# The first norm of a two-layer step, computed by halves of the features

**Trace summary.** One profiled execution on the slowest core, in us unless ns is written; L12 is line 12 of the kernel. 1 busy time (PEld: TensorE's weight loads), 2 busy tenths in 40 slices (PEclk: granted clock), 3 DMA queues, 4 the chain that ended last, 5 costly groups with the idle time before them and its releaser, 6 DMA issues. The chain is left out here.

```text
span 2019.2 us, 35092 instructions
## 1 busy us (share of the span) xinstructions
PE 1995.1 (99%) x14624; PEld 1898.5 (94%) x14624; DVE 1158.5 (57%) x1814; ACT 851.8 (42%) x1155; POOL 183.2 (9%) x217
## 2 busy tenths in 40 slices
PE   6999999999999999999999999999999999999998
PEld 3879999999998999999989898999999999999998
DVE  5525566774446674646465455767735467646463
ACT  4124444665224244434431354456642333526252
POOL 0001120000032100000220011100000410000004
PEclk9999999999999999999999999999999999999999
DMA  9523243222253232323712314422222622322222
GB/s 362 188 75 108 91 160 97 77 82 86 83 210 145 84 123 87 136 84 126 275 64 69 110 65 145 130 85 81 82 83 84 250 69 84 105 70 99 84 90 105
DMA packets 79067, 233.91 MB, mean 116 GB/s; under 512 B 7376, under 2 KB 27856, under 8 KB 78544
## 3 DMA queue, kind: packets, MB, share of 16 engines
q1 hardware_dynamic: 57312, 206.99, 29.4%
q10 hardware_dynamic: 21616, 24.93, 3.8%
HBM read 219.80 MB, written 12.09 MB: 115 GB/s over the span
## 5 line engine op out<-in xcount | busy, mean ns | idle before, releaser
L1737 PE MATMUL acc<-h_hi,weight_h 128*128 128x288 f32 x1920 | 567.4, 298 | 0.0
L1737 PE MATMUL acc<-h_hi,weight_l 128*128 128x288 f32 x1920 | 560.3, 295 | 0.0
L1737 PE MATMUL acc<-h_lo,weight_h 128*128 128x288 f32 x1920 | 560.2, 294 | 0.0
L505 ACT ACTIVATE weight_h<-raw 128x1024 fp32r<-128x1024 f32 x188 | 199.2, 1060 | 609.9 <-PE acc L1737 513.1
L1737 PE MATMUL acc<-b_hi,weight_l 128*128 128x288 f32 x1520 | 429.5, 295 | 0.0
L1737 PE MATMUL acc<-b_hi,weight_h 128*128 128x288 f32 x1520 | 429.5, 295 | 0.0
L1737 PEld LDWEIGHTS acc<-h_hi,weight_h 128*128 128x128 f32 x1920 | 358.7, 188 | 5.3 <-issue 3.4
L1737 PEld LDWEIGHTS acc<-h_lo,weight_h 128*128 128x128 f32 x1920 | 358.5, 188 | 0.8
L1737 PEld LDWEIGHTS acc<-h_hi,weight_l 128*128 128x128 f32 x1920 | 358.4, 188 | 0.0
L1737 PE MATMUL acc<-b_lo,weight_h 128*128 128x288 f32 x1264 | 356.5, 294 | 0.0
L1068 DVE TENSOR_TENSOR weight_l<-raw,weight_h 128x1024 fp32r<-128x1024 f32 x176 | 227.3, 1292 | 224.1 <-ACT weight_h L505 223.6
(11 more groups left out here) (295 smaller groups left out, 3128.2 us busy)
## 6 DMA issues: line engine op xcount, KB each, us to landing
raw<-stream SPq DMA_DIRECT2D x290, 512.0 KB, 3.5
ada_raw<-ada_in SPq DMA_DIRECT2D x48, 512.0 KB, 6.4
first_raw<-ada_in SPq DMA_DIRECT2D x36, 512.0 KB, 14.5
s_s<-state_in ACTq DMA_DIRECT2D x8, 1024.0 KB, 6.8
ret_s_out<-s_s ACTq DMA_DIRECT2D x8, 1024.0 KB, 4.4
two_raw<-ada_in SPq DMA_DIRECT2D x12, 512.0 KB, 11.0
tables<-const_in SPq DMA_DIRECT2D x2, 1246.0 KB, 13.1
x<-x_in ACTq DMA_DIRECT2D x1, 2304.0 KB, 13.2
```

Of the source, the lines that this page charges most:

```text
L505: A(weight_h[:, j % 2, :], raw[:, (j + 2) % 4, :], ACT.Copy).then_inc(h_split, 1)
L1737: last = M(acc[j % 2][:, half, 0:HALF], w, r[:, k, half * HALF:(half + 1) * HALF], start=(k == order[0] and n == 0), stop=(k == order[-1] ...
```

**Timings so far.**

| | us |
|---|---|
| median of 3 runs | 2022.48 |
| the runs | 2020.64 to 2023.28 |
| the profiled execution's own time | 2021.04 |
| its span, first to last instruction | 2019.2 |
| TensorE busy | 1995.1 (99% of the span) |
| VectorE busy | 1158.5 (57%) |
| ScalarE busy | 851.8 (42%) |

**Computes.**

```python
ada = jax.nn.silu(c) @ w_ada[l] + b_ada[l]
sh1, sc1, gt1, sh2, sc2, gt2 = jnp.split(ada[:, None, :], 6, axis=-1)
h = rmsnorm(x, norm1_g[l]) * (1.0 + sc1) + sh1
z = h @ w_in        # q, k, v, gates, recurrence, ...
...
x = x + gt1 * mix
h2 = rmsnorm(x, norm2_g[l]) * (1.0 + sc2) + sh2
x = x + gt2 * (jnp.square(jax.nn.relu(h2 @ w_mlp1[l])) @ w_mlp2[l])
```

**Patch.** Pair 0 is now shift and scale of the first 512 features, pair 1 shift and scale of the other 512: the host orders the first layer's conditioning weights so, and `add_bias` writes the pair to the two places. The norm is made in two halves of four feature tiles. VectorE multiplies x by 1/std alone; ScalarE applies scale and shift in one instruction, twice for each tile: once rounded into h_hi and once, in place, into tmp, from which VectorE takes the low part. The first two weight tiles are multiplied by K halves: the first four K steps before pair 1 is turned, the other four behind it. Group 3 is loaded into free weight slots instead of the space of h_lo, and is multiplied inside the first pair. The mean of squares stands in the middle of group 0 instead of group 1, and the spreading of 1/std ahead of the turn of pair 0. The transfers on ScalarE's queue stay as they are; the mean now waits for the constants by a semaphore of its own.

```diff
+GAINS_A, SCALED_A, HIGH_A, SUM_A, HIGH_B = range(1, 6)
...
+        early_raw = first_raw[0:3] + [[place(f"early_raw{q}", [128, 1024], F32, offs[home] + slot * 4096)
+                                       for q, (home, slot) in enumerate((("weight_h", 2), ("weight_h", 3), ("weight_l", 2), ("weight_l", 3)))]]
...
-                load_into(n, first_raw[n], first_loaded[n])
+                load_into(n, early_raw[n], first_loaded[n])
...
+            def first_high(half):
+
+                act.wait_ge(ada_ready, half + 1 + 2)
+                if half:
+                    act.wait_ge(scales_ready, 1)
+                else:
+                    act.wait_ge(first_samples, GAINS_A)
+                for m in range(4 * half, 4 * half + 4):
+                    act.wait_ge(xn_ready, m + 1)
+                    A(prompt(one(h_hi, m)), prompt(one(tmp, m)), ACT.Identity, bias=column(ada, m), scale=column(scale1, m)).then_inc(h_rounded, 1)
+                for m in range(4 * half, 4 * half + 4):
+                    act.wait_ge(h_rounded, m + 1)
+                    A(prompt(one(tmp, m)), prompt(one(tmp, m)), ACT.Identity, bias=column(ada, m), scale=column(scale1, m)).then_inc(scaled, 1)
...
                     norm_std(0)
                     ada_row_out(0)
                     ada_sum_out(0)
-                    act.wait_ge(scales_ready, 1)
-                    for m in range(KT):
-                        if m == 6:
-                            ada_row_out(1)
-                        scale_tile(m, scale1)
+                    first_high(0)
+                    ada_row_out(1)
                     ada_sum_out(1)
-                    act.wait_ge(ada_ready, 2 + 2)
-                    high(0, 0)
+                    first_high(1)
...
+            def first_norm():
...
+                def scale_and_shift(half):
...
+                    dve.wait_ge(ada_ready, half + 1 + 2)
...
+                    V.scalar_tensor_tensor(scale1[:, rows, :], ada[:, KT + 4 * half:KT + 4 * half + 4, :], 1.0, gb, ALU.add, ALU.mult).then_inc(gains_done[0], 1)
...
+                    V.tensor_tensor(cols(tmp), cols(tmp), of_half(scale1), ALU.mult).then_inc(scaled_done[0], 1)
...
+                    V.tensor_tensor(cols(h_hi), cols(tmp), of_half(ada[:, 0:KT, :]), ALU.add).then_inc(first_samples, 1)
...
+                    V.tensor_tensor(cols(tmp), cols(tmp), of_half(ada[:, 0:KT, :]), ALU.add).then_inc(sum_done[0], 1)
...
+                    last = V.tensor_tensor(samples(h_lo)[:, rows], samples(tmp)[:, rows], samples(h_hi)[:, rows].bitcast(F32), ALU.subtract)
...
+                def normal(half):
+
+                    for m in range(4 * half, 4 * half + 4):
+                        V.tensor_tensor(prompt(one(tmp, m)), prompt(one(x, m)), spread_p, ALU.mult).then_inc(xn_ready, 1)
+
+                def first_low(half):
+
+                    for m in range(4 * half, 4 * half + 4):
+                        dve.wait_ge(scaled, m + 1)
+                        V.tensor_tensor(prompt(one(h_lo, m)), prompt(one(tmp, m)), prompt(one(h_hi, m)).bitcast(F32), ALU.subtract).then_inc(h_ready, 1)
+
+                dve.wait_ge(spread, 1)
+                V.tensor_tensor(samples(tmp), samples(x), spread_s.unsqueeze(1).to_broadcast([128, KT, 2, HALF_S]), ALU.mult).then_inc(s_scaled, 1)
+                normal(0)
+                scale_and_shift(0)
+                normal(1)
+                first_low(0)
+                scale_and_shift(1)
+                first_low(1)
...
+                if p < 2:
+                    at_half = lambda t: t.rearrange("p (s h q) c -> p s h q c", s=2, h=2)[:, :, p, :, :]
...
+                    G.tensor_tensor(at_half(ada[:, 0:2 * KT, :]), ada_sum[:].rearrange("p (s q) c -> p s q c", s=2), at_half(both), ALU.add).then_inc(ada_ready, 1)
+                    return
...
             def first_mean():
+                pe.wait_ge(const_loaded, 16)
...
+                        if n == 0 and j == 0 and k % 4 == 0:
+                            pe.wait_ge(first_samples, (HIGH_A, HIGH_B)[k // 4])
...
+                if n == 0:
+                    on_high(0, 0)
+                    ada_group(3, 0, early_raw[3], first_loaded[3], lambda: on_high(1, 0), 0)
+                    on_low(0, range(4))
+                    turn(1)
+                    on_low(1, range(4))
+                    on_high(0, 4)
+                    on_high(1, 4, 2)
+                    on_low(0, range(4, KT))
+                    on_high(1, 6, 2)
+                    on_low(1, range(4, KT))
+                    return
...
-                    ada_group(0, 0, first_raw[0], first_loaded[0])
-                    ada_group(1, 0, first_raw[1], first_loaded[1], first_mean)
+                    ada_group(0, 0, first_raw[0], first_loaded[0], first_mean)
+                    ada_group(1, 0, first_raw[1], first_loaded[1])
+                    spread_root(0)
                     turn(0)
-                    spread_root(0)
                     ada_group(2, 0, first_raw[2], first_loaded[2])
-                    ada_group(3, 0, first_raw[3], first_loaded[3])
-                    turn(1)
...
-    w_ada = np.concatenate([w_ada[l][seg] for l, seg in ADA_ORDER])
+    by_half = [w_ada[0][seg][4 * half:4 * half + 4] for half in range(2) for seg in range(2)]
+    w_ada = np.concatenate(by_half + [w_ada[l][seg] for l, seg in ADA_ORDER[2:]])
```

More of the change, by code:

```diff
@@ L602, in _ @@
                     if t == 2:
-                        act.wait_ge(h_ready, lay * 2 * 9 + 1)
+                        act.wait_ge(h_ready, lay * 2 * 9 + (1 if lay else 9))
                         A(part_s(0), samples(h_hi), ACT.Copy)
@@ L1085, in shift_samples @@
             def shift_samples(n, shift_at):
-                if n == 0:
-                    V.tensor_tensor(by_sample(h_hi), by_sample(tmp), to_samples(ada[:, shift_at:shift_at + KT, :]), ALU.add).then_inc(first_samples, 1)
-                    dve.wait_ge(first_samples, 1)
                 V.tensor_tensor(by_sample(tmp), by_sample(tmp), to_samples(ada[:, shift_at:shift_at + KT, :]), ALU.add).then_inc(xn_ready, 1)
             def low(n, shift_at):
[L1094 to L1098, removed]
+                dve.wait_ge(h_rounded, rounded(n))
                 V.tensor_tensor(samples(h_lo), samples(tmp), samples(h_hi).bitcast(F32), ALU.subtract).then_inc(h_ready, 1)
@@ L1107, in norm @@
                 scale_samples(n, x, scale)
-                if n:
-                    root(n)
+                root(n)
                 dve.wait_ge(s_scaled, 2 * n + 1)
@@ L1115, in norm @@
                     V.tensor_tensor(prompt(one(tmp, m)), prompt(one(tmp, m)), spread_p, ALU.mult).then_inc(xn_ready, 1)
-                    if m == (0 if n else KT - 1):
+                    if m == 0:
                         dve.wait_ge(s_scaled, 2 * n + 2)
@@ L1120, in norm, with feature_half @@
                 if n % 2 == 0:
-                    dve.wait_ge(ada_used, (ADA_JOINT[n] if n else 0) * 4 + 16)
+                    dve.wait_ge(ada_used, ADA_JOINT[n] * 4 + 16)
                 low(n, shift_at)
+            def first_norm():
+                def feature_half(tile, half):
+                    return tile[:, 4 * half:4 * half + 4]
+                def scale_and_shift(half):
+                    cols = lambda tile: by_sample(tile)[:, 4 * half:4 * half + 4]
+                    of_half = lambda rows: to_samples(rows)[:, 4 * half:4 * half + 4]
+                    rows = slice(4 * half, 4 * half + 4)
+                    gb = small[:, 0:1, S_G1 + 4 * half:S_G1 + 4 * half + 4].rearrange("p o k -> p (o k)").unsqueeze(2).to_broadcast([128, 4, GROUPS])
+                    dve.wait_ge(ada_ready, half + 1 + 2)
+                    gains_done, scaled_done = ((first_samples, GAINS_A), (first_samples, SCALED_A)) if half == 0 else ((scales_ready, 1), (s_scaled, 2))
+                    V.scalar_tensor_tensor(scale1[:, rows, :], ada[:, KT + 4 * half:KT + 4 * half + 4, :], 1.0, gb, ALU.add, ALU.mult).then_inc(gains_done[0], 1)
+                    dve.wait_ge(*gains_done)
+                    dve.wait_ge(s_scaled, 1)
+                    V.tensor_tensor(cols(tmp), cols(tmp), of_half(scale1), ALU.mult).then_inc(scaled_done[0], 1)
+                    dve.wait_ge(*scaled_done)
+                    high_at = (HIGH_A, HIGH_B)[half]
+                    V.tensor_tensor(cols(h_hi), cols(tmp), of_half(ada[:, 0:KT, :]), ALU.add).then_inc(first_samples, 1)
+                    dve.wait_ge(first_samples, high_at)
+                    sum_done = ((first_samples, SUM_A), (xn_ready, 9))[half]
+                    V.tensor_tensor(cols(tmp), cols(tmp), of_half(ada[:, 0:KT, :]), ALU.add).then_inc(sum_done[0], 1)
+                    dve.wait_ge(*sum_done)
+                    last = V.tensor_tensor(samples(h_lo)[:, rows], samples(tmp)[:, rows], samples(h_hi)[:, rows].bitcast(F32), ALU.subtract)
+                    if half == 0:
+                        last.then_inc(h_ready, 1)
+                def normal(half):
```

(28 more changed lines are left out.)

4 lines of the change are left out of this document (2 added, 2 removed).

**Forecast.** TensorE, busy 99% of the span, was taken as the bound, so only the start could move: -4.5 + 2.8 - 0.5 + 3.8 = +1.6 us, giving 2024.1, predicted as 2024.0 us, range 2020 to 2028.

**Effect.** The kernel needs nearly the same time, 0.16% more.

The changed kernel takes 2025.28 us (median of 22 runs, 2024.31 to 2026.38) against 2022.09 for the kernel before: a ratio of 1.0016 with a 95% interval of 1.0010 to 1.0021, about 3.2 us more.

The account below looks back on a forecast made before the run.

Parts of the forecast that it names:

- The entry: Start up to the first product: the moved mean ends at 25.4, first product at 33.0 against 37.51, 4.5 us earlier.
- The exit: From tile 0 complete to tile 2: weights follow 3.77 us later, with 1.9 us of new TensorE wait.
- What then lies between, on TensorE: First product to tile 2: pair 1 turned at 41.3, tile 0 complete at 48.55, tile 2 at 52.4 instead of 50.77.
- the prediction's own case: Tile 2 starts later, so the kernel takes 0.6 to 3.6 us more, 2022.5 to 2026; chance 0.58.
- Rival B: TensorE's clock falls to the lower level in a new wait of the pair; whole stretch costs 12.8 us; chance 0.09.
- Rivals A and C: A: mean at upper level, TensorE hardly waits, 2018 to 2022, chance 0.13. C: exit hides entry's gain, 2022 to 2023, 0.20.

Follow-up runs that it names:

- e11: The kernel before, with eight unread products filling TensorE's waits for the turn of pair 1 and the first high samples: median 2021.31 us beside 2022.07, ratio 0.9986 to 1.0004.
- e3: The kernel before, with the mean of squares alone moved into group 0: median 2022.88 us, ratio 0.9992 to 1.0011.
- e1: The changed kernel, with group 3 left in one piece ahead of tile 1's high half: median 2024.13 us, ratio to the kernel before 1.0000 to 1.0019.
- e4: The changed kernel, with group 3 whole and pair 1 turned after two high steps of tile 1: 2021.70 us, ratio to the kernel before 0.9991 to 1.0009.

**Why the prediction was right, and where it was too small.**

The direction was right, and 2025.28 lies in the range. The predicted loss, 1.6 us, was half of the 3.2 measured (3.6 between the profiles). The mean's records from 19 to 20 us and from 23 to 24 (number, busy time and mean ns of one):

```profile
L1843 PE MATMUL misc<-qk,const 128*64 128x288 f32 x6 | 1.7, 700 | 10.7 <-DVE qk L1070 10.7
...
L1843 PE MATMUL misc<-qk,const 128*64 128x288 f32 x12 | 1.6, 406 | 0.0
```

The granted clock (third number from the end) from 18 to 22 us, in the changed kernel, in e11 and in the kernel before:

```profile
18.00:22.00 4.00, 3.20 (x14) 1.91 (x16) 3.51 (x6) 1.75 (x3) 0.00 (x0) 1.00 1.03 410
...
18.00:22.00 4.00, 3.45 (x10) 0.48 (x8) 3.51 (x5) 1.68 (x3) 0.00 (x0) 0.50 1.03 410
...
18.00:22.00 4.00, 3.44 (x10) 0.49 (x8) 3.51 (x5) 1.70 (x3) 0.00 (x0) 1.00 1.03 410
```

The prediction by its steps:

- **The entry** came out right, by two errors that met. The first product came at 32.72 (33.0 predicted). The mean started at 18.80 (18.75) and took 5.96 us where 6.6 was taken, so that it ended 0.64 early; but VectorE had written the high samples at 32.32 and the first product came 0.40 later, where the prediction left 0.05. The mean, put behind an idle TensorE, ran first at the lower level of the clock: 700 ns a record at first and 406 later. This is read from the durations, in the prediction too; the granted clock that the trace gives is 1.00 all through. In e11, which starts as the kernel before does, it is 0.50 from 18 to 22 us, while the records at the place of the earlier trace rows last 742 ns (739 there) and TensorE's busy time is that of the kernel before. So a 1.00 this near the start does not tell the level; the durations do. The rule of the Trainium skill that the prediction weighed ("TensorE: Matmul & The Clock Gate", Part 1) agrees with these durations. The move cost little, and won little: in the kernel before, the entry hung on pair 1 and that on the last load, and with the mean alone moved it hangs on pair 0 in the trace (e3).
- **The exit** was right: 3.76 us from tile 0 to tile 2's weights (3.77 predicted), and a wait of 1.70 (1.9).
- **The term that was too small** is "What then lies between, on TensorE": tile 0 was to complete at 48.55 and did at 50.56. Two of its durations failed. Group 3's pieces were priced at 0.43 and 1.29, the pace of pieces that follow each other (the 4.41 us of the earlier trace rows named with it would give 0.55 a piece, as they hold the wait of the earlier trace rows); apart they took 0.98 and 1.84, 1.1 us more (e1: 0.96 for the split), and the second gains were ready at 43.41 and not at 42.35. ScalarE's instructions were priced at 0.63, from a row with a shift alone; with scale and shift the second half's eight step by 5.75 / 8 = 0.72 (43.50 to 49.25), 0.7 us more in all. Together 1.8 of the 2.0 us; the rest is small and in both directions.
- The Trainium skill, in "ScalarE: Activation LUTs", "What ACT_TABLE_LOAD costs", says that each per-partition pointer operand adds about 93 ns to an instruction. The changed kernel agrees: 0.72 beside 0.63 in the earlier trace rows.
- **Luck**: the result lies inside the prediction's own case (0.6 to 3.6 us later), but the upper end of that case was kept for a mean wholly at the lower level and for slower sample operations. Neither came (the mean took 5.96 us, an operation 0.42 to 0.43 as taken); group 3 and ScalarE filled that room instead.
- **Rival B** did not come true here: in the pair the records last 0.29 to 0.32 us on average, by kind, at the granted clock of 1.00. Its mechanism is seen, though, in e3, behind the wait for the first product.
- **Rivals A and C** would have needed tile 0 by 47; e4 reaches 46.94 by order alone, and comes out level with the kernel before (0.9991 to 1.0009).

So the shown cause is this: halving the norm let the first product start 4.8 us earlier, but the order written for TensorE put 2.3 us of tile 1's products, a split group and tile 0's low half ahead of the turn of pair 1. The second half of the norm, on three other engines, hung on that turn, and tile 2 on the second half.

**What to carry to other kernels.**

An earlier start is worth only what the last input allows: look for the instruction that releases the next gapless stretch, here the end of tile 0, and order the busy engine so that whatever feeds the other engines' chain (a turn, a copy) goes first and products that wait for nobody fill in behind it. Price a moved instruction from a row in which it stands as it will stand: alone or in a run, and with the same operands. If an experiment shortens a wait and the end does not move, the wait was a symptom.

**What the runs showed of the hardware.**

- Products of 32 columns of the array cost less in a run: four records held TensorE for 0.98 us alone, eight in a run for 0.88 and sixteen for 1.86.
- With the mean at the same place and the same instructions, it took from 5.57 us (e4) to 7.02 us (e1); in each of these traces its records lasted 694 to 695 ns between 19 and 21 us, where those of the earlier trace rows come down to 406.
- The granted clock was 0.50 behind two waits of 1.09 and 1.66 us with 1.13 us of work between them (e3); in an execution of the kernel before, with waits of 0.70 and 1.66 us and the same work, it stayed at 1.00.
